# Two transformer blocks on one core: block 1 computed tile after tile instead of stage after stage

## What was changed

Block 1 is parted by tiles from the attention on. Tile 0 alone passes through attention, gated linear attention, output projection, queries and scores, and its expert rows begin. All of that work for tile 1 is then put between the first 128 rows in the queues of TensorE, ScalarE and VectorE: one attention head every 5 rows (SECOND_PACE), the output projection from row 53 (OUT_FROM), one head of queries every 3 rows from row 85 (PQ_FROM, PQ_PACE). Masks of the woven attention are made by VectorE instead of GpSimd. Buffers are laid out anew for it: the query weights and the keys are loaded a second time for tile 1, and the input weights of block 2 are loaded during the rows, where they were loaded ahead of them. The order for tile 1's head scores is by tile, where it was by head. The core of the diff, with a comment line ahead of each engine's part:

```diff
-        gex = at(63.5, [3, 704])
+        gex = at(63.5, [2, 704])
...
-        hn2 = at(26, [REAL, D])
-        hn2T = at(34, [KD, SEQ])
-        qpT = at(0, [HEADS, SEQ])
-        score = at(8, [UNITS, 2 * NKEYS])
-        keyT = at(42, [HEADS, NKEYS])
-        diag = at(46, [DIAGS, P])
+        mixn_of = [late(5, 0, [D]), at(42, [D])]
+        mixT_of = [late(5, 2, [KD, P]), at(63, [KD, P])]
+        hn2T_of = [late(5, 3, [KD, P]), at(12, [KD, P])]
+        qpT_of = [late(1, 0, [HEADS, P]), at(24.5, [HEADS, P])]
+        keyT_of = [late(1, 1, [HEADS, NKEYS]), at(42, [HEADS, NKEYS])]
+        hn2_of = [at(54, [D]), at(30, [D])]
...
-        uring = [blk(2 + s // 4, [4, D])[:, s % 4, :] for s in range(RING)]
-        vring = [blk(4 + s // 4, [4, D])[:, s % 4, :] for s in range(RING)]
+        uring = [blk((0, 1)[s // 4], [4, D])[:, s % 4, :] for s in range(RING)]
+        vring = [blk((4, 5)[s // 4], [4, D])[:, s % 4, :] for s in range(RING)]
# SyncE: loads
+            sp_q.wait_ge(S("proj_made"), STEP_END[2])
+            sp_q.dma_start(blk(2, [KD, W_COLS]), block_of(w_out, 0)).then_inc(S("w_out_loaded0"), 16)
             sp_q.wait_ge(S("proj_made"), STEP_END[3])
             sp_q.dma_start(blk(3, [KD, W_COLS]), block_of(w_out, W_COLS)).then_inc(S("w_out_loaded1"), 16)
             sp_q.wait_ge(S("proj_made"), STEP_END[4])
-            sp_q.dma_start(blk(4, [KD, W_COLS]), block_of(w_peer_q, 0)).then_inc(S("w_pq_loaded"), 16)
-            sp_q.dma_start(blk(0, [KD, W_COLS]), block_of(w_in2, 0)).then_inc(S("w_in2_loaded"), 16)
-            sp_q.wait_ge(S("pv_made"), SB_HEADS)
-            sp_q.dma_start(blk(2, [KD, W_COLS]), block_of(w_out, 0)).then_inc(S("w_out_loaded0"), 16)
+            sp_q.dma_start(blk(0, [KD, W_COLS]), block_of(w_peer_q, 0)).then_inc(S("w_pq_loaded"), 16)
+            sp_q.dma_start(blk(4, [KD, W_COLS]), block_of(w_peer_q, W_COLS)).then_inc(S("w_pq_loaded"), 16)
             sp_q.wait_ge(S("proj_made"), len(PJ))
-            sp_q.dma_start(blk(5, [KD, W_COLS]), block_of(w_peer_q, W_COLS)).then_inc(S("w_pq_loaded"), 16)
-            sp_q.dma_start(blk(1, [KD, W_COLS]), block_of(w_in2, W_COLS)).then_inc(S("w_in2_loaded"), 16)
-
-            sp_q.wait_ge(S("mix_turned"), 4)
-            sp_q.dma_start(keyT[:, :, :], keys).then_inc(S("keys_loaded"), 16)
+            sp_q.dma_start(keyT_of[0], keys).then_inc(S("keys_loaded"), 16)
+            sp_q.wait_ge(S("mix_made"), 2)
+            for i in range(2):
+                sp_q.dma_start(blk(2 + i, [KD, W_COLS]), block_of(w_peer_q, i * W_COLS)).then_inc(S("w_pq_loaded"), 16)
+            sp_q.dma_start(keyT_of[1], keys).then_inc(S("keys_loaded"), 16)
+            sp_q.wait_ge(S("score_ready"), UNITS)
+            sp_q.dma_start(hM2[0:META, :], meta2).then_inc(S("h2_loaded"), 16)
+            for i in range(2):
+                sp_q.dma_start(blk(2 + i, [KD, W_COLS]), block_of(w_in2, i * W_COLS)).then_inc(S("w_in2_loaded"), 16)
+            sp_q.wait_ge(S("dot_ready"), TILE_ROWS)
             sp_q.dma_start(wtail[:, :, :], w_in2.rearrange("(k p) n -> p k n", p=P)[:, :, 1024:1792])\
                 .then_inc(S("w_in2_loaded"), 16)
# GpSimd: gathers
-            pool.wait_ge(S("mix_made"), REAL)
-            pool.wait_ge(S("pq_made"), HEADS)
+            pool.wait_ge(S("score_ready"), HEADS)
# ScalarE: inside the loop over rows, after row_weight(u, k)
+            def second_mixing(r):
+                i, at_ = divmod(r, SECOND_PACE)
+                if at_ == 1:
+                    if i < SB_HEADS:
+                        sb_soft(1, i)
+                    if 1 <= i <= SB_HEADS:
+                        sb_weights(1, i - 1)
+                    if i in (2, 3):
+                        factors(2, i - 2)
+                    if i in (5, 6):
+                        factors(3, i - 5)
+                if r == OUT_FROM - 6:
+                    head_roots(1)
...
+                c, at_ = divmod(r - PQ_FROM, PQ_PACE)
+                if 1 <= c <= HEADS and at_ == 0:
+                    queries_out(1, c - 1)
+                if 1 <= c <= HEADS and at_ == 2:
+                    scores_out(1, c - 1)
# VectorE: inside the loop over rows, after dot(u, k)
+            def second_mixing(r):
+                i, at_ = divmod(r, SECOND_PACE)
+                if at_ == 2 and i < SB_HEADS:
+                    sb_softplus(1, i)
+                    m = SB_HEADS + i
+                    keep_past(sp_of[1][:, m % 2, P:2 * P], "sp_made", m + 1, "sp_masked")
+                if at_ == 2 and 1 <= i <= SB_HEADS:
+                    m = SB_HEADS + i - 1
+                    keep_past(aT_of[1][:, m % 2, P:2 * P], "aT_made", m + 1, "aT_masked")
+                if at_ == 4 and 1 <= i <= SB_HEADS:
+                    sb_out(1, i - 1)
...
# TensorE: tile 0 alone, then inside the loop over rows, after the two matmuls of a row
             for c in range(HEADS):
-                if c >= 4:
-                    pe.wait_ge(S("qpT_ready"), c - 3)
-                for k in range(KD):
-                    ins = nc.tensor.matmul(ps(c % 4)[:, 0:SEQ], w_slice(4 + c // 4, (c % 4) * P, P)[:, k, :], hn2T[:, k, :],
-                                           start=(k == 0), stop=(k == KD - 1))
-                ins.then_inc(S("pq_made"), 1)
...
+                queries(0, c)
+                if c >= 1:
+                    head_scores(0, c - 1)
+            head_scores(0, HEADS - 1)
+            pe.wait_ge(S("score_ready"), HEADS)
+            def second_mixing(r):
+                i, at_ = divmod(r, SECOND_PACE)
+                if at_ == 0 and i < SB_HEADS:
+                    sb_scores(1, i)
+                if at_ == 3 and i < SB_HEADS:
+                    sb_sums(1, i)
+                if at_ == 3 and 1 <= i <= SB_HEADS:
+                    sb_values(1, i - 1)
+                if i in (4, 7) and at_ in (1, 2):
+                    gla_scores(2 if i == 4 else 3, at_ - 1)
+                if (i, at_) in ((4, 4), (7, 4)):
+                    gla_values(2 if i == 4 else 3)
+                if r in (OUT_FROM - 3, OUT_FROM - 2):
+                    mix_turn(1, r - OUT_FROM + 3)
+                n = r - OUT_FROM
+                if 0 <= n < 24 and n % 3 < 2:
+                    mix_product(1, 2 * (n // 3) + n % 3)
+                if n in (28, 29):
+                    second_turn(1, n - 28)
+                c, at_ = divmod(r - PQ_FROM, PQ_PACE)
+                if 0 <= c < HEADS:
+                    queries(1, c, (range(0, 3), range(3, 6), range(6, KD))[at_])
+                if 1 <= c <= HEADS and at_ == 1:
+                    head_scores(1, c - 1)
```

More of the change, by code:

```diff
@@ L59 @@
     0, 512, 1024, 2048, 3072, 4096, 5120, 5128)
-GLA_FACTORS = {1: 0, 2: 1, 3: 2, 4: 3}
+GLA_FACTORS = {1: 0, 2: 1}
 GLA_UNITS = 4
+ZW = (2 * P, 3 * P)
+SECOND_PACE = 5
+OUT_FROM, PQ_FROM, PQ_PACE = 53, 85, 3
 def proj_plan():
@@ L342, in ff_high @@
             else:
-                b = wblk_r[stage][:, :]
+                b = wblk_r[stage - 2][:, :]
             if stage < 2:
@@ L590, in _, with sb_soft, sb_weights @@
             nc.scalar.activation(lgt[:, :, :], lgt[:, :, :], ACT.Ln, bias=1.0).then_inc(S("lg_ln"), 1)
[L593 to L604, removed]
+            def sb_soft(t, i):
+                m = t * SB_HEADS + i
+                tmp = tmp_of[t][:, m % 2, :]
+                act.wait_ge(S("z_made"), m + 1)
+                if m >= 2:
+                    act.wait_ge(S("sp_made"), m - 1)
+                link(nc.scalar.activation(tmp, ps(z_bank(t, i))[:, 0:ZW[t]], ACT.Abs))
+                link(nc.scalar.activation(tmp, tmp, ACT.Exp, scale=-1.0))
+                nc.scalar.activation(tmp, tmp, ACT.Ln, bias=1.0).then_inc(S("z_ln"), 1)
+            def sb_weights(t, i):
+                m = t * SB_HEADS + i
+                act.wait_ge(S("s_made"), m + 1)
+                if m >= 2:
+                    act.wait_ge(S("pv_made"), m - 1)
+                nc.scalar.activation(aT_of[t][:, m % 2, :], ps(z_bank(t, i))[:, 0:ZW[t]], ACT.Exp).then_inc(S("aT_made"), 1)
             def factors_M(c):
@@ L612, in factors_M, with factors @@
                 nc.scalar.activation(stat[:, 42 + c:43 + c], pb[:, c, last:last + 1], ACT.Exp).then_inc(S("gex_made"), 1)
-            def factors(t, c):
-                u = t * 2 + c
-                g = gex[:, u % 3, :]
+            def factors(u, part):
+                t, c = divmod(u, 2)
+                g = gex[:, u % 2, :]
                 o = COL0[t]
[L618 to L635, removed]
@@ new lines, in factors @@
+                if part == 0:
+                    if u >= 2:
+                        act.wait_ge(S("o_made"), 2 * (u - 2) + 2)
+                        act.wait_ge(S("klT_made"), u + 1)
+                    at_ = 0
+                    for j in range(NSUB):
+                        n = P - SUB * j
+                        e = o + SUB * j + SUB - 1
+                        nc.scalar.activation(g[:, at_:at_ + n], pb[:, c, o + SUB * j:o + P], ACT.Exp,
```

(165 more changed lines are left out.)

351 lines of the change are left out of this document (156 added, 195 removed).

## The program it belongs to

```python
def sb_query_block(q_blk, q_pos, k, v):            # 8 heads of 64; strictly causal
    z = jnp.einsum('bhqd,bhkd->bhqk', q_blk, k).astype(jnp.float32) * (SB_HEAD_DIM ** -0.5)
    mask = jnp.arange(L)[None, :] < q_pos[:, None]
    log_1m = jnp.where(mask, jax.nn.log_sigmoid(-z), 0.0)
    between = lax.cumsum(log_1m, axis=3, reverse=True) - log_1m
    a = jnp.where(mask, jnp.exp(jax.nn.log_sigmoid(z) + between), 0.0)
    return jnp.einsum('bhqk,bhkd->bhqd', a, v.astype(jnp.float32)).astype(v.dtype)

def hybrid_mixer(hn, ...):
    ...
    sb_o = merge_heads(rmsnorm(sb_o, ...))          # stick-breaking attention
    gla_o = merge_heads(rmsnorm(gla_o, ...)) * jax.nn.silu(gr)   # gated linear attention, 4 heads
    return jnp.concatenate([sb_o, gla_o], axis=-1) @ w_out

def peer_ffn(hn, w_peer_q, sub_keys1, sub_keys2, expert_u, expert_v):
    q = (t @ w_peer_q).reshape(T, PEER_HEADS, 2, PEER_HALF)
    s1 = jnp.einsum('thd,hkd->thk', q[:, :, 0], sub_keys1).astype(jnp.float32)
    s2 = jnp.einsum('thd,hkd->thk', q[:, :, 1], sub_keys2).astype(jnp.float32)
    ...                                             # top 16 of 256 sums: 16 experts a head, 8 heads
    act = jax.nn.gelu(jnp.einsum('nkd,nd->nk', expert_u[e], xt), approximate=False)
    return jnp.einsum('nk,nkd->nd', g * act, expert_v[e])

def first_block(...):                               # 16 meta tokens + 256 tokens, D 1024
    h = h + hybrid_mixer(rmsnorm(h, norm1_g[l]), ...)
    h = h + peer_ffn(rmsnorm(h, norm2_g[l]), ...)
    return rmsnorm(h, norm_f_g)[:, N_META:]
```

## The kernel as it stood

| | |
|---|---|
| time, median of 3 runs (lowest, highest) | 1292.35 us (1283.99, 1304.9) |
| profiled execution: its time, its span | 1286.88 us, 1285.1 us |
| mean granted TensorE clock | 0.924 |
| busy: TensorE, VectorE, ScalarE, GpSimd | 83%, 55%, 41%, 41% of the span |
| DMA over the span | 341.01 MB, 265 GB/s |
| gathers issued | 289.2 us to 953.1 us |

### Its profile

The page is one execution under the profiler, slowest core; times in us unless marked ns, Lnnn a source line. Parts: engine busy times, 40 slices in busy tenths (PEclk is TensorE's granted clock), DMA queues, the critical chain, the costliest instruction groups (busy, mean ns, idle before and its releaser), DMA issues.

```text
span 1285.1 us, 12299 instructions
## 1 busy us (share of the span) xinstructions
PE 1062.3 (83%) x3960; PEld 626.1 (49%) x3960; DVE 707.1 (55%) x1545; ACT 524.7 (41%) x1271; POOL 528.7 (41%) x569
## 2 busy tenths in 40 slices
PE   5989997896787877777777777777876987999996
PEld 5767774482232222222222222222336954998995
DVE  5332214226766666666677566665557473645743
ACT  5244222024444344443446344435535532534632
POOL 0000000007777777777777777777770000000000
PEclk8987767998999999999999999998997979999998
DMA  9400506109999999999999999999980171345430
GB/s 360 152 1 1 196 1 235 76 1 345 410 407 409 408 408 406 408 406 409 405 409 384 380 409 409 410 405 404 409 336 1 66 262 66 114 182 180 182 130 33
DMA packets 104203, 341.01 MB, mean 265 GB/s; under 512 B 10080, under 2 KB 10096, under 8 KB 104016
## 3 DMA queue, kind: packets, MB, share of 16 engines
q0 software_dynamic: 73856, 268.73, 52.8%
q1 hardware_dynamic: 30288, 71.55, 15.2%
HBM read 339.20 MB, written 1.05 MB: 265 GB/s over the span
## 4 chain that ended last, share of the span: by engine, by line
PE 46%; POOL 26%; issue 9%; DMA 7%; ACT 6%; DVE 6%; SPq 0%; DVEq 0%; POOLq 0%; ACTq 0%
PE banks L1519 13%; POOL wblk L481 13%; POOL wblk L475 13%; PE banks L1504 8%; PE banks L1834 7%; DMA wblk<-in_expert_u,small 6%; PE banks L1694 6%; PE banks L1720 3%; PE banks L1671 2%; PE banks L1791 2%; PE banks L1647 2%; ACT L705 1%; ACT L691 1%; DVE wblk L1191 1%; ACT area L710 1%
## 5 line engine op out<-in xcount | busy, mean ns | idle before, releaser
L1694 PE MATMUL banks<-wblk,area 128*128 128x512 f32 x1024 | 517.8, 638 | 153.4 <-ACT area L710 151.4
L1191 DVE SCALAR_TENSOR_TENSOR wblk<-wblk,area 128x1024 f32<-128x1024 f32 x256 | 313.8, 1226 | 247.4 <-DMA wblk<-in_expert_u,small 247.4
L1694 PEld LDWEIGHTS banks<-wblk,area 128*128 128x128 f32 x1024 | 185.0, 197 | 482.8 <-ACT area L710 319.9
L475 POOL DMA_INDIRECT wblk<-in_expert_u,small x256 | 262.9, 1027 | 161.9 <-PE banks L1671 84.1
L481 POOL DMA_INDIRECT wblk<-in_expert_v,small x256 | 246.1, 961 | 78.0 <-issue 74.1
L705 ACT ACTIVATE small<-small 128x1 f32<-128x1 f32 x256 | 51.8, 202 | 354.3 <-DVE wblk L1191 353.7
L710 ACT ACTIVATE area<-ident,small 128x128 f32<-128x128 f32 x256 | 102.8, 401 | 8.4
L1834 PE MATMUL banks<-area_r 128*128 128x256 f32 x512 | 93.8, 286 | 2.2 <-DVE area_r L1409 2.2
L1519 PE MATMUL banks<-wblk_r,area_r 128*128 128x512 f32 x384 | 87.8, 389 | 0.0
L1834 PEld LDWEIGHTS banks<-area_r 128*128 128x128 f32 x512 | 81.3, 195 | 2.8 <-DVE area_r L1409 2.6
L449 POOL TENSOR_SCALAR_AFFINE_SELECT wblk<-wblk 128x128 f32<-128x128 f32 x32 | 8.6, 294 | 171.7 <-DVE wblk L974 135.0
(11 more groups left out here) (281 smaller groups left out, 1249.0 us busy)
## 6 DMA issues: line engine op xcount, KB each, us to landing
wblk<-in_w_ff SPq DMA_DIRECT2D x16, 2048.0 KB, 8.8
wblk<-in_w_in SPq DMA_DIRECT2D x8, 2048.0 KB, 11.2
wblk<-in_w_out SPq DMA_DIRECT2D x4, 2048.0 KB, 7.8
wblk<-in_w_peer_q SPq DMA_DIRECT2D x2, 2048.0 KB, 10.3
wblk<-in_expert_u,small POOLq DMA_INDIRECT x256, 6.6
wblk<-in_expert_v,small POOLq DMA_INDIRECT x256, 6.6
area<-in_w_in SPq DMA_DIRECT2D x1, 3072.0 KB, 15.2
row<-in_rows SPq DMA_DIRECT2D x1, 2564.0 KB, 21.5
```

The source lines that it names most:

```text
L475: nc.gpsimd.indirect_dma_start(out=uring[r % RING], out_offset=None, in_=expert_u, in_offset=bass.IndirectOffsetOnAxis(ap=uidx[:, u % 3, k ...
L1191: nc.vector.scalar_tensor_tensor(out=uring[r % RING], in0=uring[r % RING], scalar=1.0, in1=hn2[:, u // HEADS, :], op0=ALU.mult, op1=ALU.mu ...
L1694: ins = nc.tensor.matmul(pairs[t][:, 512 * half:512 * half + 512], diag[:, r % DIAGS, :], vring[r % RING][:, 512 * half:512 * half + 512], ...
```

## Timing with the edit

The edit cost 3.0% of the run time.

The changed kernel takes 1327.18 us (median of 4 runs, 1321.66 to 1330.77) against 1290.36 us of the kernel before (4 runs): a ratio of 1.0299, 95% interval 1.0238 to 1.0359. It is slower by about 37 us.

| | before | after | difference |
|---|---|---|---|
| first gather issued | 289.2 us | 215.6 us | -73.6 |
| first gather to the end of the last row's matmuls | 673.4 us | 790.9 us | +117.5 |
| from there to the end | 322.4 us | 322.1 us | -0.3 |

The account below looks back on a forecast made before the run. It took TensorE's chain to bound the work ahead of the rows and transfers the rows themselves. 71 us saved less 29 for loads and 6 for held-up rows gave 36 us off 1292: 1256 us, 8 in 10 between 1230 and 1290.

Parts of the forecast that it names:

- Halving the work ahead of the rows: Ahead of the expert rows: attention 38 us, output projection 13, query matmuls 13, head norms and turns 7 leave; 71 us less.
- The 45 us of attention time: Ahead of the rows: attention's column saving, estimated at 38 us, leaving some of the 45 us to waits between engines.
- Loads moved into a stage that the transfers bound: In the rows: query weights again, keys and block 2's input weights, 11.6 MB at 404 GB/s, add 29 us.
- Weaving tile 1's attention between the rows: In the rows: some 75 us of woven TensorE work fits in total, unevenly; 6 us charged for rows held up.
- strongest way to the other side: First 128 rows: woven chains add 0.7 us each, 90 us back, about 1311 us; slower by over 2% had 0.09.

## Looking back

### Why the prediction was wrong

The prediction said 1256 us (1230 to 1290), faster, from three terms; the time was 1327.18 us against 1290.36 us before.

Halving the work ahead of the rows, 71 us forecast: right. The first gather was issued at 215.6 us instead of 289.2 us, 73.6 us earlier. The parts came out near their sizes too: the work up to the output projection ended 47.9 us earlier (attention with head norms and turns was forecast at 45), the output projection was 12.3 us shorter (13), and the queries with the scores 13.7 us (13). The 45 us of attention time that the forecast took its 38 us from has no row behind it: by columns, 384 of 640, it is at most 42 of the 70.5 us.

Loads moved into a stage that the transfers bound, 29 us forecast for 11.6 MB: right in kind and nearly in size. 12.1 MB were moved between 450 us and the end of the rows, and these 204 rows took 25 us more than at the 2.60 us a row of before. The part behind the rows had no term in the forecast, and it did not change (322.1 us against 322.4 us).

Weaving tile 1's attention between the rows, 6 us forecast, because the matmuls fit in total into TensorE's idle time: this is the step that failed. The first 52.5 rows took 234.4 us, 98 us more than at 2.60 us each; about 8 of these are the time to the first row's matmul, which the kernel before had too, so the weave cost about 90 us where 6 were charged. The step counted busy time and asked whether it fits. But a woven head is a chain through three engines' queues: scores on TensorE, three functions on ScalarE, softplus and mask on VectorE, sums on TensorE, the weights on ScalarE, their mask on VectorE, the values on TensorE, and the copy out on VectorE. Of these seven links six stood one row behind the one before (the weights three rows behind the sums), and the same queues carry the rows. The prediction did name this chain as its strongest way to the other side, with the right 90 us, but that size is in part luck: it spread 0.7 us over each of 128 rows, and the runs had it as 1.7 us in each of the first 52. Its 1311 us for that case left out its own 29 us of loads; 1292 - 71 + 29 + 90 is 1340 us. It gave slower a chance of 0.09, too little. The page of before already had a sign of it: 151.4 of the 153.4 us that TensorE was idle ahead of the rows' matmuls ended with ScalarE's diagonal, so what holds ScalarE up can hold TensorE up.

The main cause of the slowdown is this spacing of the woven attention's hand-offs, one row each. In one woven head of the timeline ScalarE made no diagonal for about 7 us, and TensorE stood for 5.41 us of them; over the first 52 rows TensorE stood 74.1 us for diagonals. VectorE waited 109 us in all for woven results and started no dot products in that time, the gathers of v rows waited 81.6 us for a free buffer, and the transfers were busy for 0.74 of the stretch. The number that shows it: with the same work and the same table loads, but ScalarE's woven step three rows behind the scores instead of one and the steps after it one to four rows later, the kernel took 1267.32 us. That is 59.9 us less than the changed kernel, more than the whole loss, and 1.9% faster than the kernel before (ratio 0.9807, 0.9747 to 0.9867). Moving only VectorE's and TensorE's steps by one or two rows gave 19.3 us of it. ScalarE's wait for the scores, 13.2 us in the changed kernel, was then 48.6 us: the hold had moved from VectorE to ScalarE. Moving ScalarE's step two rows on, and the steps behind it with it, gave the other 40.6 us, and this wait fell to 1.8 us. In that order three links are longer than in the changed kernel: scores to ScalarE three rows, mask to values and values to copy two rows each; softplus, its mask and the sums still follow one row after what they need. Which share of the 40.6 us belongs to ScalarE's distance and which to the values, which moved along with it, was not tried apart.

It was the attention and not weaving as such. The output projection and most of the queries of tile 1 stand between the rows from 450 to 600 us, and these 53.75 rows took 10 us more than at 2.60 us each, no more than the 4.7 MB of loads among them need (12 us at 409 GB/s).

ScalarE's function table loads are the second part, and hang on the first. In the kernel before, the set for Exp and Ln was loaded once ahead of the attention, and the heads from 95 to 135 us show no load between their Exp and Ln. Between rows, every head has to come back from the Gelu of the row weights: ScalarE loads three sets in each woven head, for Exp, for Ln and for Exp again, and one more back to Gelu, 1.28 us each. One load for the first three gave 22.8 us in the changed order, and 2.9 us once the steps were spaced, which is hardly clear of the runs' spread. The Trainium skill, in "ScalarE: Activation LUTs", section "Table sets: the hidden batching unit", says that one set holds both exp and ln, and counts one load for the pair; here the kernel got one for each function, three a head, until that set was asked for by name, and then one.

With one load and the spacing, 1264.39 us, the first gather to the last row's end takes 724 us, still 50 us more than before. Some 30 us of these are the loads (12.1 MB at 409 GB/s). The other 20 or so lie mostly in the first rows and are not taken apart. So the 73.6 us won ahead of the rows were not all kept: even with the spacing 36 us less than before, which my prediction expected, was not reached; 24.6 us was.

With all of tile 1's steps run in one piece ahead of the rows, the kernel took 1357.35 us (one run) and its first 92 rows 2.53 us each, eight of them gathered beforehand. This rules out the new buffers as the cause of the 4.46 us a row. It also suggests that the weave of the changed kernel gained something against no weave, 30 us, though far less than the 154 us of tile 1's work, which then stood between the first gather at 216.6 us and the first row's matmul at 370.4 us.

The Trainium skill, in "Perfetto Trace Analysis", section "Optimization Strategy", says that interleaving stages with different limits may improve the time. This case agrees for the spaced order (ratio 0.9807) and not for the first one (1.0299), where the transfers fell to 0.74 of the stretch.

### What to carry to other kernels

When work is woven into a loop whose engines hand over to each other in order, the question is not only whether the busy time fits, but how many iterations lie between a producer and its consumer on another engine. Count, for each woven hand-off, how far the consumer's engine normally runs ahead of the producer's, and try that many iterations between them, as far as the buffers between the engines reach (here four diagonals); in this case one iteration was too few and three for the first link were enough for a gain. Then look at what the woven step does to the supply of the engine that waits: 16 function table loads cost 2.9 us in the spaced order, and 22.8 us, about their recorded length, in the order of the changed kernel. A wait that vanishes on one engine can come back on another, as VectorE's did on ScalarE, so read the waits of all engines after each step.

### What the runs showed of the hardware

- A table load is recorded with 1283 ns. In the timeline of one head it starts 0.02 us after the function before it and the next one starts 0.01 us after it. Taking 16 of them (20.5 us) out of the changed kernel gave 22.8 us; with the woven steps spaced, the same 16 gave 2.9 us.
- After standing 5.41 us TensorE had a granted clock of 0.50, 1.2 GHz, and a row's four records took 3.78 us instead of 1.98. So this gap cost 1.8 us more in the next row. Over the whole first stretch the granted clock was 0.83 in the changed kernel and 0.95 with the spacing and one load.
